# One decoder layer on 8 cores: the second chunk's squares summed by VectorE, query halves copied by ScalarE, and GpSimd's cross output lows spread

## The chip, the cores and the metric

The kernel runs on the 8 cores of one Trainium2 chip. Each core does its own share of the tokens with the same program and the same weights; the cores don't talk to each other. A time is the device time of one execution in microseconds, that of the slowest core. The engines of a core are TensorE (PE), VectorE (DVE), ScalarE (ACT), GpSimd (POOL) and SyncE (SP), which issues most transfers. Each runs its own list of instructions in order and waits on semaphores for the others.

## What is computed

One layer of a decoder trunk for 1024 prompt tokens and 8 samples of 8 new tokens. The part that the change touches is the projection after the first feed-forward block and the cross attention:

```python
def rmsnorm(x, g):
    xf = x.astype(jnp.float32)
    y = xf * lax.rsqrt(jnp.mean(xf * xf, axis=-1, keepdims=True) + EPS)
    return (y * g.astype(jnp.float32)).astype(x.dtype)
...
def project_in(h, w_in):
    B, T, _ = h.shape
    z = h @ w_in
    q, k, v, a, g = jnp.split(z, [WIDTH_A, 2 * WIDTH_A, 3 * WIDTH_A, 3 * WIDTH_A + WIDTH_B], axis=-1)
    heads = lambda t: t.reshape(B, T, N_HEADS_A, HEAD_DIM)
    return heads(q), heads(k), heads(v), a * jax.nn.sigmoid(g)
...
def cross_attend(h, mk, mv, w_cq, w_co):
    B, T, _ = h.shape
    q = (h @ w_cq).reshape(B, T, N_HEADS_X, HEAD_DIM_X)
    s = jnp.einsum('bthe,bmhe->bhtm', q, mk).astype(jnp.float32) * (HEAD_DIM_X ** -0.5)
    p = jax.nn.softmax(s, axis=-1)
...
    yp = ffn_half_step(yp, ffn1_norm[l], ffn1_gate[l], ffn1_up[l], ffn1_down[l])
    q, k, v, u = project_in(rmsnorm(yp, mix_norm[l]), w_in[l])
```

The layer goes on with dilated window attention, a convolution branch, one output projection, the cross attention, a second feed-forward block and a final norm.

## The kernel before

**Staging.** A core holds 600 columns: 8 sample tokens, 176 prompt tokens of its own and others that its keys and its convolution need. They lie as `x` (128 partitions, 8 channel tiles k = 0 to 7, 600 columns) and are worked on in two chunks of 300 columns. The stages follow each other: memory keys and values, first feed-forward, the projections q, then a and g (gated units), k and v, window attention, output projection, cross attention, second feed-forward.

**High and low parts.** A product in float32 accuracy is made of three products in fp32r. Each weight tile (a unit `u` of the list `SPLIT`, 128x1024) is loaded into `raw`; ScalarE rounds it to `wh` (`hi_part`, L1274), and VectorE (`lo_part`, L1734) or GpSimd (`lo_part`, L2199) subtracts to get `wl`, the low. `hi_done` and `lo_done` count the units in the order of the list, so a low can't be counted before those ahead of it. TensorE waits for a unit's low (`unit`). There are four slots. The units of interest are the late queries q2 and q3 (`LATE_QUERIES`) and a0 (`FIRST_GATED`), whose lows VectorE makes, and g0, a1, g1, whose lows GpSimd makes once that of a0 is counted.

**The norm ahead of the projections** (`NI`). The products are made from x times the gain, in `hboth`, without the root; the root is multiplied in at the end. ScalarE makes for each chunk c and tile k the high (`norm_hi`, L1305) and the square (`norm_square`, L1289); VectorE makes the low (`norm_lo`, L1709). The squares 0 to 6 are added into `rs` (six adds, `norm_adds` of GpSimd, L2207), and TensorE sums `rs` and square 7 over the partitions (`norm_sums`, L709 and L711). ScalarE takes the root (`norm_root`, L1294), VectorE the reciprocal (`norm_inverse`, L1697). The squares 1 to 7 of both chunks go round the four buffers of `sqt`, and a square waits until the one that lay in its buffer has been added: chunk 1's square 5 waits for that chunk's first add (of square 1), its square 6 for the second, its square 7 for the third. ScalarE issues, in this order: chunk 1's tiles 4 and 5 (high, square), the high of q3, tiles 6 and 7, the root of chunk 0, the high of a0, that of g0, of a1, of g1, the root of chunk 1.

**Queries.** TensorE leaves two halves of each query unit in PSUM. `queries(j)` of VectorE copies one to `hf` (L1919), adds it to the other (L1921), and multiplies by the reciprocal root into `qs` (L1923) and `Qd` (L1927, two). The bank of the second gated pair is one of the queries': `gated(1, 0)` waits for all of them (`q_out` of 12).

**TensorE's order** there: q0 to q3, `norm_sums` of chunk 1, `gated(0, 0)`, `gated(0, 1)`, `turned_roots` (L736, waits for both reciprocals), `gated(1, 0)` and so on.

**Cross attention.** Eight steps n of scores, exponent (ScalarE), `xnormalise` (VectorE, L2114, which scales `Xb` in SBUF) and `xturn` (TensorE, L1175), among the query projections cq 4 to 7 (L1093). GpSimd makes the lows of the cross output's first four units (`co`), each after `cq_done` of w + 1.

Of the kernel before, what the change touches and what calls it, by code (L numbers as in the profile page):

```python
# [26 lines left out]
ALU = mybir.AluOpType  # L27
# [6 lines left out]
KT = D // P  # L34
# [5 lines left out]
CT = WA // P  # L40
# [34 lines left out]
QCOLS = TS + QBLOCKS * QB  # L75
# [101 lines left out]
Q_BANKS = (2, 3, 6, 7)  # L177
# [48 lines left out]
def decoder_layer(nc, I, O):  # L226
# [464 lines left out]
    def _(pe):  # L691
# [13 lines left out]
        def norm_sums(N, c):  # L705

            out = ps[:, N.bank + c, 0:N.chunks[c][1]]
            pe.wait_ge(*N.after("added", (c + 1) * (KT - 2)))
            pe.matmul(out, ones[:], N.rs(c), start=True, stop=False)  # L709
            pe.wait_ge(*N.after("sq", (c + 1) * KT))  # L710
            pe.matmul(out, ones[:], N.square(c, KT - 1), start=False, stop=True).then_inc(N.sem("summed"), 1)  # L711
# [145 lines left out]
                    pe.matmul(both[:, 0], lo[:, k], hh[:, k, 0:QCOLS], start=False, stop=False)  # L857
            mm.then_inc(S("q_done"), 1)
        norm_there(NI, 1)
        norm_sums(NI, 1)  # L860
        def gated(j, w):
            hi, lo = unit("ag"[w], j)
            if j == 1:
                pe.wait_ge(S("q_out"), 3 * CT)
            if j >= 2:
                pe.wait_ge(S("glu"), j - 1)
            for k in range(KT):
                mm = three(ps[:, 4 + 2 * (j % 2) + w, 0:TA], hi[:, k], lo[:, k], hh[:, k, 0:TA], hl[:, k, 0:TA],
                           k == 0, k == KT - 1)
            mm.then_inc(S("ag_done"), 1)  # L870
# [39 lines left out]
            mm.then_inc(S("k_done"), 1)  # L910

        gated(0, 0)
        gated(0, 1)
        pe.wait_ge(*NI.after("rstd", NC))
        turned_roots(rs_all, VROWS, VT, 0)
# [344 lines left out]
    def _(act):  # L1260
# [175 lines left out]
        for u in range(OWN_UNITS):  # L1436
            n, j = SPLIT[u]
            if (n, j) in TILES_MADE and n == "cv":
                hi_part(u + SLOTS)
            after_unit(n, j)  # L1440
            if (n, j) in HALF_SUMS:

                k = HALF_SUMS.index((n, j))
                for step, t in ((5, 0), (6, 2), (7, 1), (8, 3)):
                    act.wait_ge(S("hsum"), 8 * k + step)
                    act.copy(hsumh[:, t, k], hsum[:, t]).then_inc(S("hsum_hi"), 1)
            if (n, j) == ("down", NF - 2):

                for c in range(NC):
                    for k in range(KT):  # L1450
                        norm_hi(NI, c, k)
                        norm_square(NI, c, k)
                        if (c, k) in ((1, 3), (1, 5)):
                            hi_part(LATE_QUERIES[k // 2 - 1])
                norm_root(NI, 0)
            if u + SLOTS < OWN_UNITS and u + SLOTS not in LATE_QUERIES and ((n, j) not in TILES_MADE or n == "ck"):
                hi_part(u + SLOTS)
            if (n, j) == ("q", 3):
                norm_root(NI, 1)
            if n == "a" and j:  # L1460
                glu_rows(j - 1)
            if n == "g" and j:
                conv_columns(j - 1)
            if (n, j) == ("k", 0):
                conv_columns(CT - 1)
                act.wait_ge(S("glu"), CT)
                act.dma_start(O["uT"], uT[:]).then_inc(S("channels_stored"), 16)
            if (n, j) == ("k", CT - 1):
                act.wait_ge(S("k_scaled"), NC * CT)
                act.dma_start(O["kT"], kT[:]).then_inc(S("stored"), 16)  # L1470
                act.wait_ge(S("us_new"), 1)
                act.wait_ge(S("conv_in"), 32)
                act.dma_start(O["conv"], Us[:, :, TS:PAD + TS]).then_inc(S("conv_stored"), 16)
                sample_queries()
# [185 lines left out]
    def _(dve):  # L1660
# [254 lines left out]
        def queries(j):  # L1915
            dve.wait_ge(S("q_done"), j + 1)

            q = ps[:, Q_BANKS[j], 0:QCOLS]
            dve.tensor_copy(hf[:, j, 0:QCOLS], ps[:, Q_BANKS[j], QCOLS:2 * QCOLS]).then_inc(S("q_added"), 1)  # L1919
            dve.wait_ge(S("q_added"), 2 * j + 1)  # L1920
            dve.tensor_tensor(q, q, hf[:, j, 0:QCOLS], ALU.add).then_inc(S("q_added"), 1)  # L1921
            dve.wait_ge(S("q_added"), 2 * j + 2)
            dve.tensor_tensor(qs[:, j], q[:, 0:TS], rs_all[:, 0:TS], ALU.mult).then_inc(S("q_out"), 1)  # L1923
            blocks = slice(TS, TS + QBLOCKS * QB)
            for i in range(2):
                rows = head_rows(i)
                dve.tensor_tensor(Qd[rows, j, :, i], q[rows, blocks].rearrange("p (b n) -> p b n", b=QBLOCKS),  # L1927
                                  rs_all[rows, blocks].rearrange("p (b n) -> p b n", b=QBLOCKS), ALU.mult
                                  ).then_inc(S("q_out"), 1)

        dve.wait_ge(lo_done, LATE_QUERIES[0])
        for k in range(3, KT):
            norm_lo(NI, 1, k)
            if k in (3, 5):
                lo_part(LATE_QUERIES[k // 2 - 1])
        lo_part(FIRST_GATED)
        norm_inverse(NI, 0)
        dve.wait_ge(S("mem_stored"), 16)
        dve.wait_ge(S("query_blocks"), 1)
        queries(0)  # L1940
        norm_inverse(NI, 1)
        for j in range(1, CT):
            queries(j)

        def glu_rows_lo(c):
# [241 lines left out]
    def _(pool):  # L2187
# [48 lines left out]
        for u in range(OWN_UNITS):  # L2236
            n, j = SPLIT[u]
            if n in ("up", "up_second"):
                for f in (j,) if n == "up" else (2 * j, 2 * j + 1):
                    for c in range(NC):  # L2240
                        pool.wait_ge(S("hid_hi"), NC * f + c + 1)
                        pool.tensor_tensor(hidl[:, f % 4, c], hf[:, f % 2 * NC + c], hidh[:, f % 4, c].bitcast(F32),
                                           ALU.subtract).then_inc(S("hid_lo"), 1)
            if (n, j) == ("down", NF - 2):

                pool.wait_ge(S("mem_stored"), 16)
                pool.wait_ge(S("seventh"), 14 * (NF // 2 - PLAIN))
                pool.memset(Qd[:], 0.0).then_inc(S("query_blocks"), 1)
            if (n, j) == ("down", NF - 2):
                norm_adds(NI, 0)  # L2250
                pool.wait_ge(S("down_done"), NC * KT * (NF // 2))
                pool.dma_start(perm[:], I["conv_places"]).then_inc(S("perm_in"), 16)
                norm_adds(NI, 1)
            if LO_DVE[1] <= u + SLOTS < OWN_UNITS and u + SLOTS not in LATE_QUERIES + [FIRST_GATED] + VALUES:
                if u + SLOTS == FIRST_GATED + 1:
                    pool.wait_ge(lo_done, u + SLOTS)
                lo_part(u + SLOTS)
# [4 lines left out]

        for w in range(SLOTS):
            pool.wait_ge(S("cq_done"), w + 1)
            lo_part(OWN_UNITS + w)
        for u in FIRST_FFN:
            lo_part(u)
# [107 lines left out]
```

## Time and profile before

| | us |
|---|---|
| median of 3 runs | 875.04 (874.53 to 875.34) |
| the profiled execution | 874.88 |
| its longest core, the span of the profile | 873.1 |
| the cores' spans | 870.3 to 873.1 |
| TensorE busy | 846.3, 97% of the span |
| VectorE, ScalarE, GpSimd busy | 548.1, 390.3, 449.0 |

The granted TensorE clock is 0.997 to 0.999 on all cores. The profile's times are those of core 0, from the start of its span. TensorE's idle time is what can be gained at all: 26.8 us, of which the start takes about 13 and the final norm behind the last product 6.8. Between the stages it waits seldom, and for less than 1 us at a time.

### The profile page before, as it was taken

The page shows a single profiled execution, that of the slowest core. Times are in us where ns is not written, and L with a number is a line of the kernel's source. Part 1 is how long each engine was busy: PE and PEld are TensorE (multiplying, and loading weights), DVE is VectorE, ACT ScalarE, POOL GpSimd, SP SyncE. Part 2 cuts the span into 40 slices and gives each one's busy share as a digit, 9 for nine tenths or more (in the row PEclk, how much of TensorE's full clock was granted, in tenths as well). Part 3 has the DMA queues.
Part 4 walks back from the last instruction along what each step waited for, and adds up shares of the span by engine and source line. Part 5 has one row for each costly group of instructions (what it writes and reads, how often), then busy time and mean ns, then how long its engine had stood idle before and what let it go on. Part 6 is the DMA issues. An engine that isn't in the chain of part 4 may idle for free.

```text
span 873.1 us, 15024 instructions; the slowest of 8 cores (870.3 to 873.1 us)
## 1 busy us (share of the span) xinstructions
PE 846.3 (97%) x5854; PEld 819.6 (94%) x5854; DVE 548.1 (63%) x972; ACT 390.3 (45%) x715; POOL 449.0 (51%) x250
## 2 busy tenths in 40 slices
PE   4999999999999999999999999999999999999996
PEld 4989999999999999999999899978898899999996
DVE  4898773747547475464848879987434474444445
ACT  5755425344353443534347532116653563444342
POOL 0605637676686766867686643100004226667671
PEclk9999999999999999999999999999999999999999
DMA  8666203131331413214134623468677355666661
GB/s 245 231 215 199 74 25 117 47 128 49 97 94 57 141 49 98 78 68 145 50 121 143 196 97 114 153 188 220 232 221 261 101 190 196 233 222 222 215 215 36
DMA packets 36530, 126.29 MB, mean 145 GB/s; under 512 B 5075, under 2 KB 7635, under 8 KB 35315
## 3 DMA queue, kind: packets, MB, share of 16 engines
q1 hardware_dynamic: 35076, 118.65, 41.8%
q10 hardware_dynamic: 1239, 5.42, 2.2%
q0 software_dynamic: 144, 1.25, 0.4%
q8 instruction: 47, 0.77, 0.4%
q14 instruction: 24, 0.20, 0.1%
HBM read 119.13 MB, written 6.17 MB: 144 GB/s over the span
## 4 chain that ended last, share of the span: by engine, by line
PE 78%; DVE 14%; issue 3%; ACT 2%; DMA 2%; SPq 1%; POOL 0%; DVEq 0%; ACTq 0%
PE ps L695 16%; PE ps L697 16%; PE ps L696 16%; PE ps L1066 9%; PE ps L1238 6%; DVE y L1964 4%; PE ps L1068 4%; PE ps L1105 2%; DVE wl L1734 2%; PE ps L1093 2%; DVE x L1785 2%; DMA raw<-in_split 2%; PE ps L979 2%; PE ps L945 1%; DVE hboth L1709 1%
## 5 line engine op out<-in xcount | busy, mean ns | idle before, releaser
L2199 POOL TENSOR_TENSOR wl<-raw,wh 128x1024 fp32r<-128x1024 f32 (+1 forms) x119 | 270.0, 2283 | 153.7 <-ACT wh L1274 129.4
L1274 ACT CAST wh<-raw 128x1024 fp32r<-128x1024 f32 (+1 forms) x148 | 146.4, 995 | 109.5 <-PE ps L697 73.5
L695 PE MATMUL ps<-hboth,wh 128*128 128x300 f32 (+1 forms) x472 | 145.0, 307 | 0.4 <-DVE hboth L1706 0.4
L697 PE MATMUL ps<-hboth,wh 128*128 128x300 f32 (+1 forms) x472 | 144.9, 307 | 0.0
L696 PE MATMUL ps<-hboth,wl 128*128 128x300 f32 (+1 forms) x472 | 144.7, 307 | 0.0
L2199 POOL TENSOR_TENSOR wl<-wsum,wh 128x1024 fp32r<-128x1024 f32 x36 | 88.8, 2476 | 70.8 <-ACT wh L1274 70.8
L695 PE MATMUL ps<-hidh,wh 128*128 128x300 f32 x352 | 106.7, 303 | 0.6
L697 PE MATMUL ps<-hidl,wh 128*128 128x300 f32 x352 | 105.8, 301 | 0.0
L696 PE MATMUL ps<-hidh,wl 128*128 128x300 f32 x352 | 105.4, 300 | 0.0
L1066 PE MATMUL ps<-h,wh 128*128 128x368 f32 x336 | 98.5, 362 | 0.0
L695 PEld LDWEIGHTS ps<-hboth,wh 128*128 128x128 f32 x472 | 89.1, 189 | 0.8 <-issue 0.7
L696 PEld LDWEIGHTS ps<-hboth,wl 128*128 128x128 f32 x472 | 88.9, 188 | 0.1
L697 PEld LDWEIGHTS ps<-hboth,wh 128*128 128x128 f32 x472 | 88.9, 188 | 0.0
L697 PE MATMUL ps<-hsuml,wh 128*128 128x300 f32 x288 | 86.5, 300 | 0.0
L695 PE MATMUL ps<-hsumh,wh 128*128 128x300 f32 x288 | 86.4, 300 | 0.0
L696 PE MATMUL ps<-hsumh,wl 128*128 128x300 f32 x288 | 86.4, 300 | 0.0
L1785 DVE SCALAR_TENSOR_TENSOR x<-ps,x 128x300 f32<-128x300 f32 x176 | 76.9, 458 | 10.3 <-PE ps L697 9.7
L1068 PE MATMUL ps<-h,wl 128*128 128x184 f32 x294 | 72.5, 247 | 0.0
L1274 ACT CAST wh<-wsum 128x1024 fp32r<-128x1024 f32 x36 | 37.8, 1051 | 77.3 <-DVE wsum L1854 55.9
L2199 POOL TENSOR_TENSOR wl<-early_raw,wh 128x1024 fp32r<-128x1024 f32 x4 | 9.5, 2402 | 115.7 <-ACT wh L1274 115.7
L695 PEld LDWEIGHTS ps<-hidh,wh 128*128 128x128 f32 x352 | 66.2, 188 | 2.6 <-DVE x L1785 2.5
L696 PEld LDWEIGHTS ps<-hidh,wl 128*128 128x128 f32 x352 | 66.5, 189 | 0.0
(276 smaller groups left out, 1865.0 us busy)
## 6 DMA issues: line engine op xcount, KB each, us to landing
raw<-in_split SPq DMA_DIRECT2D x148, 512.0 KB, 4.6
wd<-in_direct SPq DMA_DIRECT2D x22, 512.0 KB, 5.1
whole<-in_whole SPq DMA_DIRECT2D x16, 512.0 KB, 7.6
Kc<-in_cache_k SPq DMA_DIRECT2D x4, 640.0 KB, 5.3
Vc<-in_cache_v SPq DMA_DIRECT2D x5, 512.0 KB, 7.2
x<-in_xT SPq DMA_DIRECT2D x4, 600.0 KB, 10.7
pb<-in_prompt_bias SPq DMA_DIRECT2D x8, 281.2 KB, 7.3
early_raw<-in_split SPq DMA_DIRECT2D x4, 512.0 KB, 8.2
```

The lines of the kernel that those rows point to most:

```text
L695: pe.matmul(out, w_hi, a_hi, start=first, stop=False, skip_group_check=more)
L696: pe.matmul(out, w_lo, a_hi, start=False, stop=False, skip_group_check=more)
L697: return pe.matmul(out, w_hi, a_lo, start=False, stop=last, skip_group_check=more)
L979: mm = pe.matmul(ps[:, 6 + n % 2, 0:QP], vtok[:, t, c * P:(c + 1) * P], PT[:, n % 2, t], start=(t == 0), stop=(t == VT - 1))
L1066: mm = pe.matmul(out, hi[:, k], src[:, k], start=(k == 0), stop=(k == KT - 1))
L1068: pe.matmul(out[:, 0], lo[:, k], src[:, k, 0], start=False, stop=False)
L1093: mm = pe.matmul(ps[:, w % banks, 0:T2], tile[:, k], src[:, k], start=(k == 0), stop=(k == KT - 1))
L1238: mm = pe.matmul(ps[:, 4 + d // 2, d % 2 * T2:(d % 2 + 1) * T2], wt[:, d], hid2[:, f % 4], start=(f == 0 and d % 2 == 0), stop=(f == NF - ...
L1274: act.copy(place(u)[0][:, ks], src).then_inc(hi_done, 1)
L1785: dve.scalar_tensor_tensor(out=x[:, d, c0:c0 + cn], in0=ps[:, 4 + j % 4, 0:cn], scalar=0.5, in1=x[:, d, c0:c0 + cn], op0=ALU.mult, op1=ALU.add
L1964: dve.scalar_tensor_tensor(out=dst, in0=src, scalar=taps[:, c, j:j + 1], in1=dst, op0=ALU.mult, op1=ALU.add).then_inc(S("conv"), 1)
L2199: pool.tensor_tensor(lo[:, ks], src, hi[:, ks].bitcast(F32), ALU.subtract).then_inc(lo_done, 1)
```

## The change

It moves work in three places.

1. Chunk 1's six adds go from GpSimd (`norm_adds(NI, 1)`) to VectorE (`norm_add`, spread among its lows), and TensorE's `norm_sums(NI, 1)` goes from ahead of `gated(0, 0)` to behind it.
2. VectorE makes the low of q2 ahead of the `hboth` lows of tiles 3 to 7 and that of q3 ahead of these too; ScalarE copies the query halves, and `norm_inverse(NI, 1)` stands behind the second query in place of the first.
3. GpSimd's lows of the cross output units 1 to 3 wait for the first, second and third `xnormalise` (`xp_done`).

```diff
@@ tensor
         norm_there(NI, 1)
-        norm_sums(NI, 1)
...
         gated(0, 0)
+        norm_sums(NI, 1)
         gated(0, 1)
@@ scalar, behind hi_part(u + SLOTS)
+            if n == "q":
+                act.wait_ge(S("q_done"), j + 1)
+                act.copy(hf[:, j, 0:QCOLS], ps[:, Q_BANKS[j], QCOLS:2 * QCOLS]).then_inc(S("q_half"), 1)
@@ vector, queries(j)
-            dve.tensor_copy(hf[:, j, 0:QCOLS], ps[:, Q_BANKS[j], QCOLS:2 * QCOLS]).then_inc(S("q_added"), 1)
-            dve.wait_ge(S("q_added"), 2 * j + 1)
-            dve.tensor_tensor(q, q, hf[:, j, 0:QCOLS], ALU.add).then_inc(S("q_added"), 1)
-            dve.wait_ge(S("q_added"), 2 * j + 2)
+            dve.wait_ge(S("q_half"), j + 1)
+            add_half(q, hf[:, j, 0:QCOLS])
@@ vector
         dve.wait_ge(lo_done, LATE_QUERIES[0])
-        for k in range(3, KT):
+        lo_part(LATE_QUERIES[0])
+
+        dve.wait_ge(*NI.after("added", KT - 2))
+        norm_add(NI, 1, 1)
+        norm_add(NI, 1, 2)
+        lo_part(LATE_QUERIES[1])
+        for k in range(3, 6):
             norm_lo(NI, 1, k)
-            if k in (3, 5):
-                lo_part(LATE_QUERIES[k // 2 - 1])
+        norm_add(NI, 1, 3)
+        for k in range(6, KT):
+            norm_lo(NI, 1, k)
         lo_part(FIRST_GATED)
+        for k in range(4, KT - 1):
+            norm_add(NI, 1, k)
         norm_inverse(NI, 0)
...
-        queries(0)
-        norm_inverse(NI, 1)
-        for j in range(1, CT):
+        for j in range(CT):
+            if j == CT // 2:
+                norm_inverse(NI, 1)
             queries(j)
@@ gpsimd
-                norm_adds(NI, 1)
...
             pool.wait_ge(S("cq_done"), w + 1)
+            if w:
+
+                pool.wait_ge(S("xp_done"), w)
             lo_part(OWN_UNITS + w)
```

VectorE's list before, from its last add of the feed-forward (`x<-ps,x`) to the second reciprocal; `hboth` are the lows of the norm's tiles, `wl` those of weights (q2, q3, a0), `rs<-rs` the reciprocals:

```order
351 L1785 SCALAR_TENSOR_TENSOR x<-ps,x 128x300 [waits down_added,down_done]
352 L1709 SCALAR_TENSOR_TENSOR hboth<-x,vecs,hboth 128x300 [waits norm_hi]
353 L1709 SCALAR_TENSOR_TENSOR hboth<-x,vecs,hboth 128x300 [waits norm_hi,lo_done]
354 L1734 TENSOR_TENSOR wl<-raw,wh 128x1024 [waits hi_done]
355 L1709 SCALAR_TENSOR_TENSOR hboth<-x,vecs,hboth 128x300 [waits norm_hi] x2
356 L1734 TENSOR_TENSOR wl<-raw,wh 128x1024 [waits hi_done]
357 L1709 SCALAR_TENSOR_TENSOR hboth<-x,vecs,hboth 128x300 [waits norm_hi] x2
358 L1734 TENSOR_TENSOR wl<-raw,wh 128x1024 [waits hi_done]
359 L1697 RECIPROCAL rs<-rs 128x300 [waits norm_std]
```

The same place after, where `rs<-rs,sqt` are the adds of the squares 1 to 6:

```order
351 L1789 SCALAR_TENSOR_TENSOR x<-ps,x 128x300 [waits down_added,down_done]
352 L1713 SCALAR_TENSOR_TENSOR hboth<-x,vecs,hboth 128x300 [waits norm_hi]
353 L1738 TENSOR_TENSOR wl<-raw,wh 128x1024 [waits hi_done,lo_done]
354 L1697 TENSOR_TENSOR rs<-rs,sqt 128x300 [waits norm_sq,norm_added]
355 L1697 TENSOR_TENSOR rs<-rs,sqt 128x300 [waits norm_added,norm_sq]
356 L1738 TENSOR_TENSOR wl<-raw,wh 128x1024 [waits hi_done]
357 L1713 SCALAR_TENSOR_TENSOR hboth<-x,vecs,hboth 128x300 [waits norm_hi] x3
358 L1697 TENSOR_TENSOR rs<-rs,sqt 128x300 [waits norm_added,norm_sq]
359 L1713 SCALAR_TENSOR_TENSOR hboth<-x,vecs,hboth 128x300 [waits norm_hi] x2
360 L1738 TENSOR_TENSOR wl<-raw,wh 128x1024 [waits hi_done]
361 L1697 TENSOR_TENSOR rs<-rs,sqt 128x300 [waits norm_added,norm_sq] x3
362 L1701 RECIPROCAL rs<-rs 128x300 [waits norm_std]
```

The lows of q2 and q3 have moved ahead of five `hboth` lows; that of a0 still stands behind them all, and now has three adds ahead of it and three between it and the first reciprocal.

ScalarE's list before, from chunk 1's sixth square (the first `sqt` row is its square 5) to the root of chunk 1:

```order
268 L1289 ACTIVATE sqt<-x 128x300 [waits norm_added,down_added]
269 L1274 CAST wh<-raw 128x1024 [waits down_done,raw_full1]
...
272 L1305 ACTIVATE hboth<-x,vecs 128x300 [waits down_added]
273 L1289 ACTIVATE sqt<-x 128x300 [waits norm_added,down_added]
274 L1294 ACT_TABLE_LOAD
275 L1294 ACTIVATE rs<-ps,eps 128x300 [waits norm_summed]
276 L1274 CAST wh<-raw 128x1024 [waits q_done,raw_full2]
277 L1274 CAST wh<-raw 128x1024 [waits q_done,raw_full3]
```

And after:

```order
268 L1290 ACTIVATE sqt<-x 128x300 [waits norm_added,down_added]
269 L1275 CAST wh<-raw 128x1024 [waits down_done,raw_full1]
...
273 L1290 ACTIVATE sqt<-x 128x300 [waits norm_added,down_added]
274 L1295 ACT_TABLE_LOAD
275 L1295 ACTIVATE rs<-ps,eps 128x300 [waits norm_summed]
276 L1275 CAST wh<-raw 128x1024 [waits q_done,raw_full2]
277 L1461 COPY hf<-ps 128x188 [waits q_done]
278 L1275 CAST wh<-raw 128x1024 [waits q_done,raw_full3]
279 L1461 COPY hf<-ps 128x188 [waits q_done]
```

Nothing moves up to the high of a0 (276): it stays behind square 7, the table load and the root. The adds that the squares wait for (`norm_added`) are VectorE's now, and a copy of a query half stands behind each of the next highs.

GpSimd's list after, at the cross attention; `early_raw` are the co units 0 to 3:

```order
103 L2210 TENSOR_TENSOR wl<-early_raw,wh 128x1024 [waits hi_done,cq_done]
104 L2210 TENSOR_TENSOR wl<-early_raw,wh 128x1024 [waits hi_done,xp_done,cq_done] x3
```

The same four instructions stood there before without `xp_done`.

## Rows read from the trace of the kernel before

**Rows 1.** The page, part 1: busy us (share) xinstructions of each engine.
```profile
PE 846.3 (97%) x5854; PEld 819.6 (94%) x5854; DVE 548.1 (63%) x972; ACT 390.3 (45%) x715; POOL 449.0 (51%) x250
```

**Rows 2.** TensorE's waits, core 0: us in total, times, longest.
```profile
PE ps L695 <- DVE wl L1734: 13.1, 2, 12.9
PE ps L1175 <- DVE Xb L2114: 1.8, 2, 1.0
PE ps L855 <- DVE wl L1734: 1.6, 2, 1.0
```

**Rows 3.** Timeline, TensorE, 482 to 499: start, us, work, [idle before].
```profile
482.36 0.44 PE L855 MATMUL ps<-hboth,wh 128*128 128x376 f32 x1 [0.95 <-DVE wl L1734]
...
485.53 0.44 PE L855 MATMUL ps<-hboth,wh 128*128 128x376 f32 x1 [0.64 <-DVE wl L1734]
...
487.91 0.67 PE L709 MATMUL ps<-rs,ones 128*128 128x300 f32 x2
...
488.69 0.56 PE L695 MATMUL ps<-hboth,wh 128*128 128x392 f32 x1
...
497.50 1.11 PE L736 MATMUL ps<-ident,rs 128*120 128x1 f32 x10
498.47 0.42 PE L695 MATMUL ps<-hboth,wh 128*128 128x392 f32 x1
```

**Rows 4.** Timeline, ScalarE, 478 to 485.
```profile
478.23 0.46 ACT L1289 ACTIVATE sqt<-x 128x300 f32<-128x300 f32 x1
478.59 1.03 ACT L1274 CAST wh<-raw 128x1024 fp32r<-128x1024 f32 x1
...
480.76 0.44 ACT L1289 ACTIVATE sqt<-x 128x300 f32<-128x300 f32 x1
481.22 1.28 ACT L1294 ACT_TABLE_LOAD   x1
...
482.92 1.98 ACT L1274 CAST wh<-raw 128x1024 fp32r<-128x1024 f32 x2
```

**Rows 5.** Timeline, VectorE, 476 to 493.
```profile
476.11 0.51 DVE L1709 SCALAR_TENSOR_TENSOR hboth<-x,vecs,hboth 128x300 fp32r<-128x300 f32 x1
476.55 0.45 DVE L1785 SCALAR_TENSOR_TENSOR x<-ps,x 128x300 f32<-128x300 f32 x1
476.93 1.55 DVE L1709 SCALAR_TENSOR_TENSOR hboth<-x,vecs,hboth 128x300 fp32r<-128x300 f32 x1
...
486.29 1.21 DVE L1734 TENSOR_TENSOR wl<-raw,wh 128x1024 fp32r<-128x1024 f32 x1
...
489.85 0.36 DVE L1921 TENSOR_TENSOR ps<-ps,hf 128x188 f32<-128x188 f32 x1
...
490.33 0.71 DVE L1927 TENSOR_TENSOR Qd<-ps,rs 64x180 f32<-64x180 f32 x2
491.07 2.03 DVE L1697 RECIPROCAL rs<-rs 128x300 f32<-128x300 f32 x1
```

**Rows 6.** Timeline, GpSimd, 477 to 498.
```profile
477.30 6.72 POOL L2207 TENSOR_TENSOR rs<-rs,sqt 128x300 f32<-128x300 f32 x6
487.57 9.47 POOL L2199 TENSOR_TENSOR wl<-raw,wh 128x1024 fp32r<-128x1024 f32 x4 [3.56 <-DVE wl L1734]
```

**Rows 7.** VectorE by line, whole span: ns of one, minimum/median/maximum.
```profile
L1693 DVE TENSOR_TENSOR rs<-rs,sqt x6: 418/425/426, 16.5 to 19.2; 128x256 f32<-128x256 f32 x6
L2169 DVE TENSOR_TENSOR sg<-sg,rs x21: 349/2021/2579, 719.3 to 857.8; 128x184 f32<-128x184 f32 x21
```

**Rows 8.** Timeline, cross attention, core 0: VectorE, TensorE, GpSimd.
```profile
666.15 3.42 DVE L2114 TENSOR_SCALAR Xb<-Xb,stat 88x256 f32<-88x256 f32 x1
...
670.44 0.35 DVE L2114 TENSOR_SCALAR Xb<-Xb,stat 88x256 f32<-88x256 f32 x1
...
669.62 0.37 PE L1175 MATMUL ps<-ident,Xb 88*128 88x88 f32 x2 [0.99 <-DVE Xb L2114]
...
662.30 7.12 POOL L2199 TENSOR_TENSOR wl<-early_raw,wh 128x1024 fp32r<-128x1024 f32 x3 [113.10 <-ACT wh L1274]
```

**Rows 9.** Core 6: its span and clock, and the same `Xb` on its timeline.
```profile
core 6: 872.7 us, clock 0.999
...
666.90 1.04 DVE L2114 TENSOR_SCALAR Xb<-Xb,stat 88x256 f32<-88x256 f32 x1
```

## The prediction

> **What bounds the kernel now.** The page comes first: TensorE is busy 846.3 us of a span of 873.1 [rows 1], so a change pays only where TensorE waits. TensorE's waits come next [rows 2]. The longest, 12.9 us for a weight low, lies in the first microseconds of the span and the change doesn't touch it. Two others are aimed at: 1.6 us in front of q2 and q3, for lows that VectorE makes (0.95 and 0.64 on the timeline [rows 3]), and 0.99 of the 1.8 us in the cross attention, for the scaled `Xb` [rows 8]. Most that can be won directly is 1.6 + 1.0 = 2.6 us, 0.3%. The third view is the timeline of VectorE, ScalarE and GpSimd around 476 to 499 us, since the change rewrites their order there. All times below are on core 0's clock. Starts are read off the rows; of two instructions of VectorE that follow directly the second starts some 0.07 us before the first one's end (476.11 + 0.51 against 476.55 [rows 5]).
>
> **Part 1 and 2 up to the first gated unit.** TensorE would like to begin `gated(0, 0)` earlier than at 488.69 [rows 3]: without the two waits (1.6) and with the sums behind it (488.69 - 487.91 = 0.8) at about 486.3. It needs the low of a0. That low hangs on ScalarE's high, which stands behind the root of chunk 0, which stands behind square 7, which waits for chunk 1's third add. GpSimd had that add done by 480.7: six adds from 477.30 take 6.72, 1.12 each [rows 6], and square 7 starts at 480.76 [rows 4]. Now VectorE makes it, behind this list:
>
> - The low of tile 1 at 476.93 no longer runs against GpSimd's adds: 0.5 instead of 1.55 us [rows 5]. One more add to x and one more low bring VectorE to 478.2. The low of q2 (1.21, 1.13 net [rows 5]) lasts until 479.3, 2 us before TensorE wants it, so that wait goes.
> - The first add: 256 columns took 0.42 [rows 7], so 300 take 0.46, done at 479.8. Square 5 stood at 478.23 and waits for it until 479.85. Behind it stands the high of q3 (from 0.35 behind the square, 1.03 long [rows 4]): done at 481.2 instead of 479.6. The low of q3 is done at 482.4, still a microsecond ahead of TensorE. That wait goes too.
> - Three `hboth` lows at 0.44 (483.7) and the third add (484.2). Square 7 starts at 484.25, 3.5 us later than before. From square 7 to the high of a0 it takes 482.92 - 480.76 = 2.16 [rows 4]: high from 486.4 to 487.4. VectorE's low of a0 takes 1.21: done at 488.65.
>
> So TensorE begins `gated(0, 0)` at 488.7, where it began before. The two waits are not won, they are handed on into one of 2.4 us (486.3 to 488.7) in front of a0. What was won for q2 and q3 is therefore worth nothing on its own, and the sums (0.8) have moved behind this point, so they count again.
>
> **From there to the second gated pair.** A unit of 24 matmuls takes 4.4 us (488.69 to 497.50 are two [rows 3]), so `gated(0, 0)` ends at 493.1. Then TensorE waits for three things of VectorE in a row: the sixth add, the second reciprocal, the last query. VectorE starts its adds 4 to 6 at 488.6. At the same moment GpSimd is let go, since the low of a0 is counted and the high of g0 is made (487.4 + 0.3 for a half's copy + 1.0 = 488.7): three lows of 2.37 us each in a row (9.47 / 4 [rows 6]). Before, that run of lows lay beside reciprocals and query work, and these kept their length: the reciprocal of 491.07 took 2.03 in the midst of it, an add of halves 0.36 [rows 5, 6]. An add of two operands in SBUF doesn't: `sg<-sg,rs` has a minimum of 0.35 and a median of 2.02, with a maximum of 2.58 [rows 7], which is its own time plus one GpSimd low. It waits for the low in progress, and goes ahead of the next one.
>
> The Trainium skill ("SBUF — State Buffer", section "SBUF: two separate sides") says it as a rule: a VectorE instruction with two SBUF inputs and a GpSimd instruction that reads SBUF take one shared port pair in turn, each for its whole length. By that rule the adds here are exposed, and the rows agree; by a rule of evenly shared bandwidth they would only be somewhat longer and the sum below would lose some 4 us.
>
> So: add 4 passes (489.05), GpSimd's low of g0 runs to 491.4, add 5 to 491.85, the low of a1 to 494.2, add 6 to 494.65. TensorE waits 1.55 us (493.1 to 494.65), sums (0.8) to 495.45 and does `gated(0, 1)` to 499.85. VectorE does the first reciprocal (2.0) to 496.65, two queries at 1.22 each (489.85 to 491.07, the copy being ScalarE's now [rows 5]) to 499.1, the second reciprocal to 501.1, two queries to 503.55. TensorE turns the roots at 501.1 (a wait of 1.3) and begins `gated(1, 0)` at 503.6 (a wait of 1.5) instead of 498.47 [rows 3]. **Cost: 5.1 us.** VectorE's copies of the halves, four times 0.38, are saved in this sum. ScalarE's four copies are hidden: the root of chunk 1 that stands behind them has nothing to work on until 495.5. Behind this point TensorE and VectorE go on relative to each other as before, and I find no later wait of TensorE that is long enough to take up more than half a microsecond, so the 5.1 stay.
>
> **Part 3, the cross attention.** On core 0 the scaling of `Xb` took 3.42 instead of 0.35, beside three lows of GpSimd from 662.30 to 669.42 [rows 8]. With the second low held back until this scaling is done, it ends at 666.5, the turn needs no wait, and 1.0 us is won. On core 6 the same scaling took 1.04 and there is nothing to win [rows 9]. The spread lows end at about 676, and their first reader, the cross output, begins at 692: cost nothing; if that cover were gone, 2.4 us a low. Bounds: 0 to 1.0.
>
> **The sum.** The slowest core decides. Core 0: 873.1 + 5.1 - 1.0 = 877.2. Core 6: 872.7 + 5.1 - 0 = 877.8. The execution takes 874.88 - 873.1 = 1.8 us more than its span, which gives 879.6. The profiled execution is 0.16 below the median of 875.04, within its spread, so I leave it. **Forecast: 879.6 us, 0.5% slower.**
>
> **Rivals.**
>
> 1. *The adds pass GpSimd.* If none of adds 5 and 6 is held, add 6 is done at 490.1, the last query at 499.0, and TensorE, with no wait, is at 493.1 + 0.8 + 4.4 + 1.0 = 499.3: 0.8 late. Core 6 gives 872.7 + 0.8 + 1.8 = 875.3, no change that can be told. If only one is held (2.3 more for VectorE), `gated(1, 0)` starts at about 501.2, 2.7 late: 877.2. For it: the two engines start within 0.3 us of each other, and an add that gets in first costs nothing. Against: GpSimd's request falls into add 4, and add 5 must wait for add 4's result. 12% and 16%.
> 2. *Faster, the other side.* If VectorE got the third add to ScalarE by 481, the high of a0 would keep its time, TensorE would begin `gated(0, 0)` at 486.3, and with adds that pass it would gain 2.4 - 0.8 = 1.6. Core 6: 872.7 - 1.6 + 1.8 = 872.9; this case decides as soon as the third add comes earlier than 2.4 us before my 484.2. Against it: five items of VectorE, 2.9 us of work, lie between the start of the low of q3 (481.3) and that add's end. For it: I may have missed slack, and the two waits that are attacked are real. 12%.
> 3. *The adds lose each turn.* On core 0 `Xb` was held across the boundary of two lows [rows 8]. If adds 5 and 6 wait for all three lows they end at 497.1, and `gated(1, 0)` begins 7.5 late: 882.0. Against: the maximum of 2.58 over 21 instructions of this kind. 8%.
> 4. *The third part doesn't do what it says*: a low that is let go by `xp_done` could fall onto the next scaling. The next is due 2.5 us or more behind it, so this is inside the bounds of part 3 and changes no case by more than 1.0.
>
> **How the numbers follow.** The forecast holds 52%. A measurement of this kernel can tell about 0.2%, 1.75 us, so "faster" is below 873.3 and "slower" above 876.8. Faster: rival 2, 0.12. Within: the first half of rival 1, 0.12. Slower: 0.52 + 0.16 + 0.08 = 0.76. The range leaves out rivals 2 and 3 (0.20): from 875.0 (rival 1) to 881.2 (the forecast, with the waits of TensorE 1.5 longer).
>
> **What would show it.** In the profile after: no wait of the query matmuls; a wait of about 2.4 us of `gated(0, 0)` for the low of a0, whose high on ScalarE starts 3.5 us later; square 7 waiting for VectorE's `rs`; adds 5 and 6 of VectorE near 2.8 us in place of 0.46; waits of TensorE for `rs`, the reciprocal and the queries of 1.3 to 1.6 each; `Xb` at 0.35 on all cores. I am wrong if the high of a0 keeps its time, or if the adds stay at 0.46.

## The result and the profile after

| | before | after |
|---|---|---|
| median, same chip | 874.78 (874.10 to 875.34) | 881.50 (881.00 to 882.03) |
| profiled execution | 874.88 | 882.03 |
| spans of the 8 cores | 870.3 to 873.1 | 875.5 to 880.2 |
| granted TensorE clock, mean of a core | 0.997 to 0.999 | 0.993 to 0.997 |
| TensorE busy | 846.3 | 850.8 |

The ratio is 1.0076, with a 95% interval of 1.0064 to 1.0089: slower by 6.7 us. The forecast was 879.6 with a range to 881.2, so the sign and most of the size came, and the time lies 0.3 us above the range. Two numbers in the table weren't in the prediction at all: the clock has fallen on every core, and TensorE does the same products but is busy 4.5 us longer.

The page's first part after, which answers to [rows 1]. It shows core 7, the slowest:

```profile
span 880.2 us, 15027 instructions; the slowest of 8 cores (875.5 to 880.2 us)
PE 850.8 (97%) x5854; PEld 824.1 (94%) x5854; DVE 543.1 (62%) x974; ACT 390.9 (44%) x719; POOL 442.6 (50%) x244
```

TensorE's waits on core 7, which answer to [rows 2]:

```profile
PE ps L695 <- DVE wl L1738: 15.5, 3, 12.3
PE ps L695 <- DVE Qd L1929: 1.3, 1, 1.3
...
PE ps L1176 <- DVE Xb L2125: 0.8, 1, 0.8
...
PE ps L736 <- DVE rs L1701: 0.5, 1, 0.5
```

The wait of the query matmuls (L855) is gone, as wanted. The line for weight lows holds a new one, and two lines are new. Where they lie is seen on TensorE's timeline (start, duration, line, and in brackets the wait just before), the answer to [rows 3]:

```profile
489.00 0.67 PE L695 MATMUL ps<-hboth,wh 128*128 128x392 f32 x1 [2.98 <-DVE wl L1738]
...
494.90 0.67 PE L709 MATMUL ps<-rs,ones 128*128 128x300 f32 x2
...
500.88 1.21 PE L736 MATMUL ps<-ident,rs 128*120 128x1 f32 x10 [0.51 <-DVE rs L1701]
...
503.40 0.66 PE L695 MATMUL ps<-hboth,wh 128*128 128x392 f32 x1 [1.31 <-DVE Qd L1929]
...
510.53 0.49 PE L880 MATMUL ps<-ident,uT 128*128 128x128 f32 x3
```

The row of 489.00 is `gated(0, 0)`, that of 503.40 `gated(1, 0)`, and the last one the first turn behind it. Read the durations of the units from the starts: 489.00 to 494.90 is 5.9 us and 503.40 to 510.53 is 7.1, where the same work takes 4.4. The table by stretch says why (length, busy time of PE, PEld, DVE, ACT, POOL, then the granted clock, DMA share and GB/s):

```profile
486.00:489.00 3.00, 0.02 (x1) 0.03 (x1) 1.37 (x2) 2.99 (x7) 0.05 (x1) 1.00 0.02 10
489.00:492.00 3.00, 3.00 (x9) 3.00 (x10) 2.79 (x3) 2.31 (x4) 3.00 (x2) 0.50 0.52 162
492.00:495.00 3.00, 3.00 (x17) 3.00 (x17) 3.00 (x2) 0.00 (x0) 3.00 (x2) 0.93 0.55 183
...
503.40:506.00 2.60, 2.60 (x8) 2.60 (x9) 1.49 (x3) 1.53 (x3) 0.51 (x1) 0.50 0.02 6
506.00:509.00 3.00, 3.00 (x11) 3.00 (x10) 0.00 (x0) 0.00 (x0) 1.86 (x1) 0.50 0.08 15
509.00:512.00 3.00, 3.00 (x18) 2.96 (x18) 0.00 (x0) 1.22 (x2) 0.10 (x1) 0.92 0.42 160
```

A granted clock of 0.50 is the lower level, 1.2 GHz. TensorE stood still for 2.98 us and came back at half speed; it had two small waits around the turned roots (0.51 and 1.31) and fell again. In 3 us at half speed 9 to 11 matmuls start; in the stretches at 0.92 and 0.93 it is 17 or 18.

ScalarE's timeline, the answer to [rows 4]:

```profile
484.39 0.46 ACT L1290 ACTIVATE sqt<-x 128x300 f32<-128x300 f32 x1 [1.83 <-DVE rs L1697]
484.86 1.28 ACT L1295 ACT_TABLE_LOAD   x1
486.15 0.51 ACT L1295 ACTIVATE rs<-ps,eps 128x300 f32<-128x300 f32 x1
486.56 1.03 ACT L1275 CAST wh<-raw 128x1024 fp32r<-128x1024 f32 x1
```

VectorE's, the answer to [rows 5], and GpSimd's, the answer to [rows 6]:

```profile
483.83 0.46 DVE L1697 TENSOR_TENSOR rs<-rs,sqt 128x300 f32<-128x300 f32 x1
...
487.63 1.23 DVE L1738 TENSOR_TENSOR wl<-raw,wh 128x1024 fp32r<-128x1024 f32 x1 [2.45 <-ACT wh L1275]
488.77 5.62 DVE L1697 TENSOR_TENSOR rs<-rs,sqt 128x300 f32<-128x300 f32 x3
494.31 2.02 DVE L1701 RECIPROCAL rs<-rs 128x300 f32<-128x300 f32 x1
...
502.55 0.71 DVE L1929 TENSOR_TENSOR Qd<-ps,rs 64x180 f32<-64x180 f32 x2
```

```profile
488.95 7.68 POOL L2210 TENSOR_TENSOR wl<-raw,wh 128x1024 fp32r<-128x1024 f32 x3 [10.96 <-DVE wl L1738]
```

This is the chain that was forecast. Square 7 waits for VectorE's third add, then come the table load and the root, and only then the high of a0; VectorE idles 2.45 us for it. Three adds take 5.62 us beside the GpSimd lows, where one takes 0.46 alone: the first 0.46, the other two 2.47 each.

**One number for each core.** The cores reach this place up to 3 us apart for reasons that lie ahead of it, so I compare a stretch of one core: from the start of `norm_sums` of chunk 0 (first L709) to the first turn behind `gated(1, 0)` (L880). Before, the 8 cores take 26.9 to 27.4, 27.11 on average. The rest of the document calls this the stretch. It starts here on core 7 after and on core 0 before:

```profile
475.69 0.74 PE L709 MATMUL ps<-rs,ones 128*128 128x300 f32 x2 [0.18 <-POOL rs L2218]
```

```profile
475.62 0.74 PE L709 MATMUL ps<-rs,ones 128*128 128x300 f32 x2
```

| | stretch of cores 0 to 7, us | mean |
|---|---|---|
| before | 27.2 27.1 27.0 27.4 26.9 27.0 27.2 27.0 | 27.11 |
| after | 33.6 32.1 33.6 33.6 33.6 33.6 33.5 34.8 | 33.54 |

The stretch grew by 6.4 on average. The mean span grew by 6.0 (871.6 to 877.7), so it holds the whole loss, less some 0.4 that the third part won.

### The profile page after: what moved, and what is told of

The parts are those of the page before. It is cut to its first block, busy times and chain, and to the rows that moved or that the text cites. A ratio compares the mean times of both kernels' runs of the same rounds, so it can differ in the third digit from the quotient of the medians.

```text
span 880.2 us, 15027 instructions; the slowest of 8 cores (875.5 to 880.2 us)
## 1 busy us (share of the span) xinstructions
PE 850.8 (97%) x5854; PEld 824.1 (94%) x5854; DVE 543.1 (62%) x974; ACT 390.9 (44%) x719; POOL 442.6 (50%) x244
## 3 DMA queue, kind: packets, MB, share of 16 engines
q0 software_dynamic: 144, 1.25, 0.4%
## 4 chain that ended last, share of the span: by engine, by line
PE 77%; DVE 14%; issue 4%; ACT 2%; DMA 2%; SPq 1%; POOL 0%; DVEq 0%; ACTq 0%
PE ps L695 16%; PE ps L697 15%; PE ps L696 15%; PE ps L1067 9%; PE ps L1239 6%; DVE y L1975 4%; PE ps L1069 4%; PE ps L1106 2%; PE ps L1094 2%; DVE wl L1738 2%; DMA raw<-in_split 2%; DVE x L1789 2%; PE ps L980 2%; PE ps L946 1%; DVE rs L1701 1%
## 5 line engine op out<-in xcount | busy, mean ns | idle before, releaser
L695 PE MATMUL ps<-hboth,wh 128*128 128x300 f32 (+1 forms) x472 | 147.1, 312 | 4.7 <-DVE wl L1738 3.0
L697 PE MATMUL ps<-hboth,wh 128*128 128x300 f32 (+1 forms) x472 | 146.6, 311 | 0.0
L695 PEld LDWEIGHTS ps<-hboth,wh 128*128 128x128 f32 x472 | 90.6, 192 | 5.3 <-issue 5.2
L697 PEld LDWEIGHTS ps<-hboth,wh 128*128 128x128 f32 x472 | 90.2, 191 | 0.0
```

Of the source, the lines that this page charges most:

```text
L695: pe.matmul(out, w_hi, a_hi, start=first, stop=False, skip_group_check=more)
L697: return pe.matmul(out, w_hi, a_lo, start=False, stop=last, skip_group_check=more)
```

## The experiments

All of them were timed beside the kernel before on the same chip, whose median there was between 875.4 and 875.9. The ratios compare with that.

### The third part alone

```diff
@@ the kernel before, gpsimd
             pool.wait_ge(S("cq_done"), w + 1)
+            if w:
+                pool.wait_ge(S("xp_done"), w)
             lo_part(OWN_UNITS + w)
```

> The kernel before with the third part alone (GpSimd's cross output lows 1 to 3 wait for the first three scalings of Xb). Theory: the 3.42 us scaling and TensorE's 0.99 us wait go on the cores that had them, and nothing else moves: slowest core 0.3 to 1.0 us less, so 874.0 (+-0.4). Rival (the cores that decide had no such wait, or the low lands on the next scaling): no difference, 874.8.

874.36 us, ratio 0.999 (0.9979 to 1.0000). The spans are 870.1 to 871.7, the stretch is unchanged at 27.11. Before, cores 0, 1 and 4 had two waits for `Xb` (1.8 us in all, 0.99 of it in [rows 8]) and the others one of 0.8. One is left on every core, and it is 0.8:

```profile
PE ps L1175 <- DVE Xb L2114: 0.8, 1, 0.8
```

The scaling that took 3.42 on core 0 takes 0.35. The third part does what it says and is worth 1.0 us on a core that had the collision, 0.4 on average (the mean span falls from 871.6 to 871.2); in the time of the slowest core it can barely be told, as the interval reaches 1.0000. It has no share in the loss.

### The first part taken back

```diff
@@ the changed kernel, tensor
         norm_there(NI, 1)
+        norm_sums(NI, 1)
...
         gated(0, 0)
-        norm_sums(NI, 1)
@@ vector
-        dve.wait_ge(*NI.after("added", KT - 2))
-        norm_add(NI, 1, 1)
...
-        for k in range(4, KT - 1):
-            norm_add(NI, 1, k)
@@ gpsimd
+                norm_adds(NI, 1)
```

> The changed kernel without its first part: chunk 1's adds are GpSimd's again and the sums stand ahead of gated(0,0); the early lows of q2 and q3, the copies by ScalarE and the cross attention's part stay. Theory: no wait of TensorE over 0.5 us at q2, q3 or a0, full clock, gated(0,0) near 487.1 instead of 488.7 and gated(1,0) near 496.9 instead of 498.5: 1.5 less than the kernel before, and 0.3 to 1.0 less by the cross attention: 873 to 874. Rival (ScalarE's copies or the early lows make a0 late by themselves): gated(0,0) at 488.7 or later, no gain, 875 to 878.

874.02 us, ratio 0.9973 (0.9962 to 0.9985): parts 2 and 3 without part 1 are faster than the kernel before. The stretch is 25.5 to 26.5, mean 25.93, 1.2 less than before where I had expected 1.5. Cores 0, 4 and 6 still wait 0.3 for the low of a query, and the cores that reach the place late wait in front of the sums, core 7 the longest:

```profile
488.27 0.77 PE L709 MATMUL ps<-rs,ones 128*128 128x300 f32 x2 [0.91 <-DVE hboth L1713]
```

So with parts 2 and 3 in place the whole loss comes with part 1, the adds and the sums.

### The adds out of GpSimd's way

Two edits, either of which lets adds 4 to 6 run alone. In one, GpSimd starts its run of lows only behind the sixth add. In the other, VectorE makes the three adds ahead of the low of a0, while it idles for that high.

```diff
@@ the changed kernel, gpsimd
                 if u + SLOTS == FIRST_GATED + 1:
                     pool.wait_ge(lo_done, u + SLOTS)
+                    pool.wait_ge(*NI.after("added", 2 * (KT - 2)))
```

> The changed kernel, with GpSimd's low of g0 (and so a1 and g1) waiting for chunk 1's sixth add: the only thing taken away is that adds 5 and 6 run beside GpSimd's lows. Waits theory with the clock (two adds are held 4.4 us, VectorE is late for the reciprocals and the last query, and TensorE's idle time before the second gated pair also costs it half its clock there): adds at 0.46 us, last query done near 499, gated(1,0) begins at 501.1 instead of 503.4 and takes 4.4 instead of 7.1 us: 5.0 less, 876.5. Waits alone (the clock falls whatever the waits): 2.3 less, 879.2. Rival (the adds aren't what is late): no difference, 881.5.

```diff
@@ the changed kernel, vector
+        for k in range(4, KT - 1):
+            norm_add(NI, 1, k)
         lo_part(FIRST_GATED)
-        for k in range(4, KT - 1):
-            norm_add(NI, 1, k)
```

> The changed kernel, with the adds 4 to 6 of VectorE moved ahead of the low of a0, into the 2.45 us in which VectorE waits for ScalarE's high of a0. If the order alone made the adds late, this gives what e_pool_waits gives, with no wait added: 876.5 (clock theory) or 879.2 (waits alone). If ScalarE's high of a0 isn't the late thing, the low of a0 moves back by the adds' 1.3 us and gated(0,0) begins at 490.3 instead of 489.0.

877.68 us (ratio 1.0026, 1.0014 to 1.0039) and 877.55 us (1.0025, 1.0012 to 1.0038). VectorE and GpSimd of the first one, core 4:

```profile
488.45 1.62 DVE L1697 TENSOR_TENSOR rs<-rs,sqt 128x300 f32<-128x300 f32 x3
```

```profile
490.22 7.03 POOL L2210 TENSOR_TENSOR wl<-raw,wh 128x1024 fp32r<-128x1024 f32 x3 [13.15 <-DVE rs L1697]
```

Three adds take 1.62 instead of 5.62, and GpSimd's three lows 7.03 instead of 7.68. In the second version VectorE makes the adds while it would have idled, and still waits for the high of a0, here on core 1:

```profile
485.72 1.61 DVE L1697 TENSOR_TENSOR rs<-rs,sqt 128x300 f32<-128x300 f32 x3
488.25 1.22 DVE L1738 TENSOR_TENSOR wl<-raw,wh 128x1024 fp32r<-128x1024 f32 x1 [0.93 <-ACT wh L1275]
```

What is left on TensorE is the wait of 3.0 for the low of a0, and no other:

```profile
488.68 0.66 PE L695 MATMUL ps<-hboth,wh 128*128 128x392 f32 x1 [3.00 <-DVE wl L1738]
...
495.60 0.67 PE L709 MATMUL ps<-rs,ones 128*128 128x300 f32 x2
```

The stretch spreads, though: 28.4 30.0 29.9 28.4 31.0 28.4 31.0 29.9 in the first, 29.7 31.0 29.9 29.9 28.4 28.4 28.4 28.4 in the second. All 16 cores have the same wait, yet 7 of them take 28.4, the others up to 31.0. The row of 488.68 shows what the others lose: `gated(0, 0)` takes 6.9 us, at a granted clock of 0.59:

```profile
488.68:495.60 6.92, 6.92 (x25) 6.92 (x26) 5.35 (x12) 2.30 (x4) 5.38 (x3) 0.59 0.46 155
495.60:508.00 12.40, 12.40 (x74) 12.10 (x74) 5.87 (x12) 5.68 (x8) 6.72 (x4) 1.00 0.40 129
```

So 28.4 is the floor of this order, and the clock's fall behind one wait of 3.0 us costs 0 to 2.6 us. That is also why neither 876.5 nor 879.2 came: the stretch fell by 3.9 and 4.3 in place of the 5.0 of the clock case, since a slow `gated(0, 0)` has no wait behind it any more that hides it.

### TensorE kept busy in its waits

Matmuls that nobody reads are put where TensorE waits, into PSUM banks that are free there. First in two places, ahead of `gated(0, 0)` (17) and behind the turned roots (7); then in all four, with 6 more ahead of the sums and 6 ahead of the roots, these held until the root of chunk 1 is there. What the kernel computes is the same.

```diff
@@ the changed kernel, tensor
         norm_there(NI, 1)
+        for i in range(17):
+            pe.matmul(ps[:, 4, 0:TA], hh[:, i % KT, 0:P], hh[:, i % KT, 0:TA], start=True, stop=True)
...
         turned_roots(rs_all, VROWS, VT, 0)
+        for i in range(7):
+            pe.matmul(ps[:, 1, 0:TA], hh[:, i % KT, 0:P], hh[:, i % KT, 0:TA], start=True, stop=True)
@@ the second version has these too
         gated(0, 0)
+        for i in range(6):
+            pe.matmul(ps[:, 5, 0:TA], hh[:, i % KT, 0:P], hh[:, i % KT, 0:TA], start=True, stop=True)
         norm_sums(NI, 1)
         gated(0, 1)
+        pe.wait_ge(*NI.after("std", NC))
+        for i in range(6):
+            pe.matmul(ps[:, 1, 0:TA], hh[:, i % KT, 0:P], hh[:, i % KT, 0:TA], start=True, stop=True)
```

> The changed kernel, with 17 matmuls that nobody reads in TensorE's wait for the low of a0 and 7 behind the turned roots; every wait of the other engines stays. Clock theory: the granted clock stays 1.00 from 486 to 512, gated(0,0) takes 4.4 instead of 5.9 us (which only lengthens the wait for the sixth add), gated(1,0) still begins near 503.4 and takes 4.4 instead of 7.1: 2.7 less, 878.8. Rival (the clock falls for another reason, at that time of the span): still 0.50 there, 881.5 or more.

880.39 us, ratio 1.0061 (1.0044 to 1.0078), between the two values expected and, by the time alone, not to be told from the changed kernel. The traces tell more. The first place worked on every core, and TensorE has the full clock in `gated(0, 0)`. At full speed the waits behind it come into sight, here on core 0:

```profile
494.44 0.77 PE L709 MATMUL ps<-rs,ones 128*128 128x300 f32 x2 [0.99 <-DVE rs L1701]
...
500.87 1.21 PE L736 MATMUL ps<-ident,rs 128*120 128x1 f32 x10 [0.86 <-DVE rs L1705]
```

Behind these two the clock fell once more on cores 0, 1 and 6, where the stretch is 33.6; on the other five it is 32.1. Core 0, with the granted clock as the third number from the end:

```profile
502.00:509.00 7.00, 7.00 (x31) 6.75 (x31) 2.75 (x8) 1.53 (x3) 2.38 (x1) 0.76 0.06 19
```

So the second fall doesn't need the long wait ahead of it.

> The changed kernel with matmuls that nobody reads in all of TensorE's waits there: 17 ahead of gated(0,0), 6 ahead of the sums, 6 ahead of the turned roots and 7 behind them. Clock theory: the granted clock stays at its full level on all eight cores from 484 to 512, where the run with two of the four places filled still had three cores fall; gated(1,0) begins near 503.4 and takes 4.4 on each: 878.5. Rival (idle time isn't what lets the clock fall): some cores at 0.50 again and 880 or more.

With all four places filled: 879.40 us, ratio 1.0041 (1.0027 to 1.0054). The granted clock is 1.00 on all cores from 484 to 508, and on to 512, core 0 among them:

```profile
484.00:508.00 24.00, 24.00 (x138) 22.93 (x137) 16.61 (x25) 11.54 (x18) 12.54 (x6) 1.00 0.39 122
```

The stretch is 32.1 on all eight cores (32.07 to 32.13), the fastest that the changed order allows, and its spread is gone. That is 5.0 us above before, where the prediction had 5.1. The time is 0.9 above the 878.5 that I gave for it, but that number was worked out from the first pair of times: 3.7 above a kernel before of 874.78. Here the kernel before took 875.92, and the difference is 3.5, so nothing is left over. The fall of the clock itself is 33.54 - 32.09 = 1.5 us of a mean core in the profile of after, and 2.7 us of its core 7.

### The changed kernel once more

> The changed kernel unaltered, for which cores lose the full clock and what it costs. If the fall of the clock is a matter of chance in each execution, a 3 us wait for the low of a0 stands on all cores again, the granted clock falls to 0.50 within the first gated unit on most of them, and gated(1, 0) runs slow (5.9 to 7.1 us from start to the first turn in place of 4.4) on a set of cores that is not the same as in the first profile, where cores 1 alone was free of it and core 7 lost most; the slowest core changes. If it is a property of a core, core 7 is last again and core 1 free again. Ratio to the kernel before 1.006 to 1.009 in either case.

880.98 us, ratio 1.0068 (1.0055 to 1.0082). The stretch is now 32.0 32.1 32.1 32.1 32.1 34.6 33.6 33.4: core 7 isn't last, core 5 is, and cores 0 to 4 are free of loss where core 1 alone was. So it isn't a property of a core; which cores lose changes from one execution to the other. Core 0 of this run:

```profile
488.25 0.66 PE L695 MATMUL ps<-hboth,wh 128*128 128x392 f32 x1 [2.99 <-DVE wl L1738]
495.37 0.67 PE L709 MATMUL ps<-rs,ones 128*128 128x300 f32 x2
...
500.67 1.11 PE L736 MATMUL ps<-ident,rs 128*120 128x1 f32 x10
502.62 0.42 PE L695 MATMUL ps<-hboth,wh 128*128 128x392 f32 x1 [0.83 <-DVE Qd L1929]
```

Here the first gated unit was slow almost to its end (7.1 us), and that cost nothing: it filled the time in which TensorE would have waited for the sixth add and the second reciprocal. With only 0.83 left to wait for the queries, the clock stayed at its full level and `gated(1, 0)` took 4.35. Over the 16 cores of the two profiles it is the same without exception. Six waited 0.8 to 1.0 us for the queries, had no wait for the reciprocal, and kept the clock (stretch 32.0 to 32.1). Ten waited 0.5 to 0.9 for the reciprocal and then 1.31 for the queries, and lost it (33.4 to 34.8). No run sets the waits and the slow first unit separately, so which of the two decides is not shown. A wait of that size doesn't always bring a fall: in the kernel before, six of the eight cores wait 1.3 to 1.4 us for the low of a late query and keep a granted clock of 1.00. Core 1 of the kernel before, the wait and then the stretch around it (the clock is the third number from the end):

```profile
481.12 0.44 PE L855 MATMUL ps<-hboth,wh 128*128 128x376 f32 x1 [1.42 <-DVE wl L1734]
```

```profile
476.00:492.00 16.00, 14.52 (x90) 13.77 (x90) 15.77 (x22) 9.96 (x16) 11.41 (x8) 1.00 0.61 203
```

The Trainium skill ("TensorE: Matmul & The Clock Gate", section "Part 1: The HAM clock gate") says that the clock follows how busy TensorE has lately been and that the same kernel comes out differently from one run to the next; the two profiles agree with the second point, with stretches between 32.0 and 34.8 for the same instructions.

### The high of a0 ahead of square 7

If the loss comes from where ScalarE makes that high, moving this one instruction should turn the sign.

```diff
@@ the changed kernel, scalar
                         if (c, k) in ((1, 3), (1, 5)):
                             hi_part(LATE_QUERIES[k // 2 - 1])
+                        if (c, k) == (1, 6):
+                            hi_part(FIRST_GATED)
...
-            if u + SLOTS < OWN_UNITS and u + SLOTS not in LATE_QUERIES and (...):
+            if u + SLOTS < OWN_UNITS and u + SLOTS not in LATE_QUERIES + [FIRST_GATED] and (...):
                 hi_part(u + SLOTS)
```

> The changed kernel, with ScalarE's high of a0 issued right behind chunk 1's square 6, ahead of square 7, the table load and the root of chunk 0. Theory (the place of this one high behind square 7 starts the whole loss): high of a0 near 482.1 instead of 486.6, its low at 485.1 to 486.3, gated(0,0) at 486.3 instead of 489.0, no fall of the clock before it; GpSimd's low of g0 still hangs on a high behind the root and starts near 488.4, behind the adds (486.3 to 487.7), so they stay at 0.46; gated(1,0) begins near 496.9: 1.6 before where the kernel before had it, 6.6 before the changed one with its clock. Time 873 to 874. Rival (the adds are held wherever they stand): gated(0,0) at 486.3 but the last query again near 501, 878.

872.80 us, ratio 0.9967 (0.9954 to 0.9979): faster than both kernels. Core 4, TensorE, then VectorE:

```profile
487.26 0.42 PE L695 MATMUL ps<-hboth,wh 128*128 128x392 f32 x1 [0.46 <-DVE wl L1740]
491.60 0.67 PE L709 MATMUL ps<-rs,ones 128*128 128x300 f32 x2
```

```profile
482.16 1.22 DVE L1740 TENSOR_TENSOR wl<-raw,wh 128x1024 fp32r<-128x1024 f32 x1 [0.94 <-ACT wh L1275]
...
485.89 1.22 DVE L1740 TENSOR_TENSOR wl<-raw,wh 128x1024 fp32r<-128x1024 f32 x1
487.03 1.62 DVE L1699 TENSOR_TENSOR rs<-rs,sqt 128x300 f32<-128x300 f32 x3
488.56 2.02 DVE L1703 RECIPROCAL rs<-rs 128x300 f32<-128x300 f32 x1
```

The wait is 0.46 instead of 3.00, the unit takes 4.34, and the clock stays at 1.00 on the cores. The adds are done by 488.65, and GpSimd, which still waits for the high of g0, begins behind them:

```profile
488.77 9.42 POOL L2212 TENSOR_TENSOR wl<-raw,wh 128x1024 fp32r<-128x1024 f32 x4 [10.62 <-ACT wh L1275]
```

One moved instruction took away the collision too. The stretch is 25.84 to 25.88 on all cores.

### The high of q3 ahead of square 5

VectorE idles 0.94 us in the rows above, for the high of q3. The same move is made there.

```diff
@@ the version with the early high of a0, scalar
                         norm_hi(NI, c, k)
+                        if (c, k) == (1, 5):
+                            hi_part(LATE_QUERIES[1])
                         norm_square(NI, c, k)
-                        if (c, k) in ((1, 3), (1, 5)):
-                            hi_part(LATE_QUERIES[k // 2 - 1])
+                        if (c, k) == (1, 3):
+                            hi_part(LATE_QUERIES[0])
```

> The version with the early high of a0, and ScalarE also makes the high of q3 ahead of chunk 1's square 5 instead of behind it. My theory says the position of these highs among the squares is what holds TensorE up. With only the high of a0 early, one wait of 0.46 us of the first gated unit for the low of a0 is left, since VectorE idles 0.94 us for the high of q3, which ScalarE makes behind square 5, which waits 1.64 us for VectorE's first add. With the high of q3 ahead of the square, VectorE's 0.94 goes, the low of a0 ends some 0.9 earlier (486.0 instead of 487.0) and TensorE's wait of 0.46 goes: gated(1, 0) begins and ends 0.4 to 0.5 earlier on every core, ratio to the kernel before 0.996. Rival: something else (the highs of tiles 6 and 7, or the lows that read them) is next in line and the 0.46 stays: 0.9967 as before.

871.96 us, ratio 0.9964 (0.9950 to 0.9977), not to be told from the version before it by the times. The trace can tell them: the stretch is 25.16 to 25.20 on all cores, 0.7 less (0.5 forecast), and no wait is left in it. VectorE, core 4, now without the 0.94 between its adds and the low of q3:

```profile
479.02 1.04 DVE L1701 TENSOR_TENSOR rs<-rs,sqt 128x300 f32<-128x300 f32 x2
479.98 1.22 DVE L1742 TENSOR_TENSOR wl<-raw,wh 128x1024 fp32r<-128x1024 f32 x1
```

With both highs early the stretch is 0.75 below that of parts 2 and 3 alone (25.93). Whether part 1 earns this or the early highs do is open: no run moves the highs while the adds stay on GpSimd.

## Why the prediction came out as it did

| mean stretch, us | | step |
|---|---|---|
| before | 27.11 | |
| without waits for a0's high or the adds (both highs early) | 25.18 | |
| a0's high early, q3's not | 25.86 | +0.68 |
| a0's high late, adds alone, full clock | 28.40 | +2.54 |
| adds beside GpSimd's lows, full clock | 32.09 | +3.69 |
| the changed kernel, first and second profile | 33.54, 32.73 | +1.5, +0.6 |

**Up to the first gated unit: the mechanism right, the wait a little longer.** The two query waits are gone and come back as one for the low of a0. From the sums of chunk 0, square 7 starts 8.70 us later on core 7 (484.39 - 475.69) where it was 5.14 on core 0 before, 3.6 later for a forecast of 3.5, and the low of a0 ends 0.14 behind its forecast, both counted from those sums. The wait is 3.0 and not 2.4, mostly because TensorE got there sooner than I said (0.4); `gated(0, 0)` begins 0.2 later than forecast. Moving the high shows the chain: from the 28.40 of the cores at full clock the stretch falls by 2.5, as the wait does.

**The adds: right, and somewhat shorter.** Adds 4 to 6 take 5.62 us; the working gives 6.05 (488.6 to 494.65), with 2.8 for each held add where 2.47 was measured. That VectorE waits for the GpSimd low in progress and passes ahead of the next holds on all cores profiled with this order (5.58 to 5.64 us for the three), and the two experiments price it at 3.7 us of the stretch. Rivals 1 and 3 are out. The 882.0 of rival 3 lies nearest to the measured time, but that is luck: its adds would have ended some 8 us after their start.

**The sum 5.1 at full clock: right.** 32.09 - 27.11 = 5.0. TensorE's waits at full clock are smaller than the prediction's (0.9 to 1.0 for the add instead of 1.55, 0.86 instead of 1.3, 1.3 instead of 1.5): the unit begins 0.2 later and the adds end sooner, and the sums and the unit behind them take 5.6 us where I had 5.2. The end of the last query is set by VectorE and stays.

**The step that failed** is the duration of the gated units: "A unit of 24 matmuls takes 4.4 us (488.69 to 497.50 are two [rows 3])". I took it from a place where TensorE doesn't wait, and used it behind waits that the same forecast had put there. In their place the runs showed a granted clock of 0.50 for part of two units. `gated(0, 0)` took 5.7 to 7.2 us on 15 of the 16 cores of the two profiles (4.5 on core 2 of the first), which is hidden by the waits for the add and the reciprocal. `gated(1, 0)` took 5.7 to 7.1 on 10 of 16, which nothing hides: 1.3 to 2.8 us of the stretch. The slowest core is the time, and it pays. In all eight executions of the changed kernel the longest core has a mean granted clock of 0.993, the lowest of the eight, as core 7 of the first profile and core 5 of the second have. In ratios, the kernel with its clock kept is at 1.0041 and the changed one at 1.0076 and 1.0068, so the clock is worth 2.4 to 3.1 us. That is more than the 1.9 missing, because at full clock the kernel stays below the forecast, which is a ratio of 1.0052 (879.6 of 875.04). The upper end of the range had 1.5 for longer waits and nothing for the clock, so it fell short by 0.3.

**The third part: right in its worth**, 0 to 1.0 by the core; its wait of 0.99 is gone and no case changed. `Xb` at 0.35 on all cores came on six: in the first profile after, one scaling still takes 0.62 on core 0 and 1.02 on core 5, without a longer wait of TensorE.

**Rival 2 was the right lever.** It said that 872.9 would follow if the high of a0 kept its time, and asked for an earlier third add. Taking the high out from behind the square that needs that add did it by another way, with the third add as late as in the changed kernel: 872.80. That the two numbers agree is partly chance, since the kernel before took 875.92 beside this one and 875.04 in the prediction; the stretch gained 1.25 of the 1.6 that the rival had.

## What to carry to other kernels

When an instruction list is rewritten, follow each step that another engine waits for back through its own engine's list: the conversion that TensorE needed stood behind a square that waited for the very adds that were moved, and moving that one conversion took 7.7 us off a stretch to which the whole change had added 6.4. When a forecast puts new waits of a microsecond or more in front of TensorE, give the case that the products behind them run at the lower clock a price and a chance of its own, and ask whether another wait behind them hides it. And when the slowest of several cores is the time, a loss that falls on a core by chance counts almost in full.

## What the hardware showed that I had not expected

- Behind the same wait of 3.0 us the cores lost between 0 and 2.6 us (16 cores, the two experiments with the adds out of the way), and the lower clock could last through a whole unit: 7.1 us at a mean grant of 0.57 for work of 4.4.
- Behind waits of 0.99 and 0.86 us, with no long wait ahead of them, the clock fell on 3 of 8 cores; behind a wait of 1.3 to 1.4 us in the kernel before it fell on none of six.
- A slow unit can cost nothing: on the six cores where `gated(0, 0)` lasted 7.0 to 7.2 us, the waits behind it shrank to one of 0.8 to 1.0 and the clock stayed up in the next.
- Filling every wait with matmuls that nobody reads brought 1.5 us a core back in the stretch and made all eight alike to 0.06 us. Moving the high of a0 gave 7.7: 2.5 for the wait, 3.7 for the collision with GpSimd's lows that went with it, and that same 1.5.
